# GpSimd makes the coefficients' low part in the second value pass, and twelve row gathers move into that pass

## The edit

The units in the hidden stage go from 96 to 92 and in the first pass from 64 to 56, so that the second pass, which takes what is left, goes from 80 to 92. In the second pass (g of 128 and up) the low part of the coefficients is computed by GpSimd, ahead of the gather of that step; in the first pass it stays with VectorE. The semaphore for it is split into one for each pass.

```diff
-HIDDEN_UNITS, FIRST_PASS_UNITS = 96, 64
+HIDDEN_UNITS, FIRST_PASS_UNITS = 92, 56
...
+        c_ready = [sem("c_ready_dve"), sem("c_ready_pool")]
...
+        def wait_c(engine, g):
+
+            engine.wait_ge(c_ready[g // KEYS], g % KEYS + 1)
+
+        def split_c(engine, namespace, g):
+            s = g % VB
+            engine.wait_ge(c_split, g + 1)
+            namespace.tensor_tensor(c_lo[:, s], coef[:, s], c_hi[:, s].bitcast(F32), ALU.subtract).then_inc(c_ready[g // KEYS], 1)
...
             @block.gpsimd
             def _(pool):
                 for g in range(STEPS):
+                    if g >= KEYS:
+                        split_c(pool, nc.gpsimd, g)
                     sparse.gather(pool, used[g])
                     if g < len(scatters):
                         scatter.issue(pool, scatters[g])
...
                     split_v(g)
-                    split_c(g)
+                    if g < KEYS:
+                        split_c(dve, nc.vector, g)
                     if g == KEYS:
                         dve.wait_ge(consts_landed, 32)
                         add_h(dve, 0)
                     if g >= 2:
                         sparse.add(dve, used[g - 2])
                     sparse.dot(dve, used[g])
```

More of the change, by code:

```diff
@@ L1982, in value_phase @@
         g_landed, h_landed, v_landed = ([sem(f"{n}_landed{u}") for u in range(VB)] for n in "ghv")
-        v_split, v_ready, gated, c_split, c_ready, v_done = (
-            sem("v_split"), sem("v_ready"), sem("gated"), sem("c_split"), sem("c_ready"), sem("v_done"))
+        v_split, v_ready, gated, c_split, v_done = sem("v_split"), sem("v_ready"), sem("gated"), sem("c_split"), sem("v_done")
+        c_ready = [sem("c_ready_dve"), sem("c_ready_pool")]
         consts_landed, y_landed, added = sem("consts_landed"), sem("y_landed"), sem("added")
@@ L2068, in _ @@
                         if g >= VB:
-                            sp.wait_ge(c_ready, g - VB + 1)
+                            wait_c(sp, g - VB)
                         sp.dma_start(coef[:, s], t["hidden"][j, :, tok]).then_inc(h_landed[s], 16)
@@ L2112, in _ @@
                         pe.wait_ge(v_ready, g + 1)
-                        pe.wait_ge(c_ready, g + 1)
+                        wait_c(pe, g)
                         for b in range(PASS_TILES):
@@ L2151, in multiply @@
                     nc.vector.tensor_tensor(coef[:, s], coef[:, s], gate[:, s], ALU.mult).then_inc(gated, 1)
[L2153 to L2156, removed]
                 multiply(0)
```

## What the kernel has to compute

```python
def peer_rows(xr, wq, k1, k2, u_tab, v_tab):
    ...
    u_sel = jnp.take(u_tab, expert, axis=0)
    act = jax.nn.gelu(jnp.einsum('lhkd,ld->lhk', u_sel, xr).astype(f32), approximate=False)
    coef = (gate * act).astype(xr.dtype)
    return jnp.einsum('lhk,lhkd->ld', coef, jnp.take(v_tab, expert, axis=0))
```

## The kernel as it stood

| | |
|---|---|
| time, median of three | 3498.38 us (3496.54 to 3509.26) |
| profiled execution | 3499.79 us, span 3498.0 us |
| busy over the span | TensorE 91%, VectorE 70%, GpSimd 52%, ScalarE 31% |
| mean granted TensorE clock | 0.955 |
| first value pass, 2500 to 2600 us | TensorE 100.00 us busy (443 products), VectorE 77.13, DMA share 0.99, 358 GB/s |
| second value pass, 3200 to 3300 us | in the rows below (433 products) |
| GpSimd, subtraction of 128x1024 in earlier stages | 2,412 to 2,686 ns each |
| ScalarE in the second pass | coefficients' high part 516 ns, GELU 203 ns, gate 295 ns |

### Its profile

The page is one execution under the profiler, slowest core; times in us unless marked ns, Lnnn a source line. Parts: engine busy times, 40 slices in busy tenths (PEclk is TensorE's granted clock), DMA queues, the critical chain, the costliest instruction groups (busy, mean ns, idle before and its releaser), DMA issues. The chain is left out here.

```text
span 3498.0 us, 47647 instructions
## 1 busy us (share of the span) xinstructions
PE 3182.9 (91%) x16719; PEld 2796.1 (80%) x16719; DVE 2443.6 (70%) x5656; ACT 1077.6 (31%) x2014; POOL 1809.8 (52%) x1506
## 2 busy tenths in 40 slices
PE   4999768888989989989999299997999999989998
PEld 3999654444789989989999299996888888768776
DVE  3930745545358899958886177775878888989995
ACT  3321224444222211112221133332444444534443
POOL 4883147800060037777886478775878884222210
PEclk9999858899999999999999699998999999999999
DMA  4795248801288055559998399998999998999994
GB/s 169 288 335 195 98 152 315 313 32 56 84 336 338 30 167 178 168 188 312 308 299 273 116 355 383 387 381 294 356 366 364 361 352 326 401 389 403 401 374 166
DMA packets 302598, 945.33 MB, mean 270 GB/s; under 512 B 56736, under 2 KB 158240, under 8 KB 253760
## 3 DMA queue, kind: packets, MB, share of 16 engines
q1 hardware_dynamic: 197760, 457.69, 37.1%
q0 software_dynamic: 102912, 478.63, 36.9%
q10 hardware_dynamic: 1728, 6.49, 0.5%
HBM read 742.76 MB, written 199.45 MB: 269 GB/s over the span
## 5 line engine op out<-in xcount | busy, mean ns | idle before, releaser
L1632 POOL DMA_INDIRECT scratch_gates<-routes_merged,routes_at x768 | 947.8, 1234 | 506.2 <-DVE route_wide_buf L1883 257.5
L2121 PE MATMUL val_acc<-n_hi 128*128 128x512 f32 x1536 | 602.3, 392 | 43.5 <-DVE n_lo L2156 41.7
L2122 PE MATMUL val_acc<-n_lo,n_hi 128*128 128x512 f32 x1536 | 599.7, 390 | 0.0
L2123 PE MATMUL val_acc<-n_hi,n_lo 128*128 128x512 f32 x1536 | 599.5, 390 | 0.0
L1679 POOL DMA_INDIRECT sparse_rows<-in_uv_rows,routes_at x256 | 356.5, 1393 | 408.8 <-DVE mixed L1713 358.4
L1549 PE MATMUL route_hidden<-n_hi,route_u_both 128*128 128x384 f32 x1280 | 435.7, 340 | 27.0 <-DMA route_u_both<-scratch_u_split 18.0
L1690 DVE CUSTOM_DVE_ANT_0 sparse_rows<-sparse_rows,mixed 128x1024 f32<-128x1024 f32 x288 | 350.0, 1219 | 121.0 <-DMA sparse_rows<-in_uv_rows,routes_at 108.6
L1550 PE MATMUL route_hidden<-n_lo,route_u_both 128*128 128x384 f32 x1280 | 434.4, 339 | 0.0
L1713 DVE SCALAR_TENSOR_TENSOR mixed<-sparse_rows,sparse_coef,mixed 128x1024 f32<-128x1024 f32 x288 | 364.2, 1281 | 68.1 <-ACT sparse_coef L1704 67.8
L2121 PEld LDWEIGHTS val_acc<-n_hi 128*128 128x128 f32 x1536 | 289.5, 188 | 114.1 <-DVE n_lo L2145 47.3
L2145 DVE TENSOR_TENSOR n_lo<-val_v_raw,n_hi 128x1024 fp32r<-128x1024 f32 x256 | 312.1, 1219 | 93.1 <-ACT n_hi L2093 93.0
(11 more groups left out here) (300 smaller groups left out, 5941.6 us busy)
## 6 DMA issues: line engine op xcount, KB each, us to landing
val_v_raw<-in_v_rows SPq DMA_DIRECT2D x256, 512.0 KB, 6.6
route_u_both<-scratch_u_split SPq DMA_DIRECT2D x160, 512.0 KB, 5.5
scratch_gates<-mixed POOLq DMA_DIRECT2D x96, 512.0 KB, 51.9
val_gate<-scratch_gates SPq DMA_DIRECT2D x256, 192.0 KB, 6.9
val_coef<-scratch_hidden SPq DMA_DIRECT2D x256, 192.0 KB, 7.2
scratch_u_split<-inproj_u_both POOLq DMA_DIRECT2D x40, 1024.0 KB, 5.1
scratch_u_split<-sb_u_both POOLq DMA_DIRECT2D x40, 1024.0 KB, 5.2
scratch_hidden<-route_hidden_out SPq DMA_DIRECT2D x160, 192.0 KB
```

The costliest lines, as they stand in the source:

```text
L1632: pool.indirect_dma_start(self.t["gates"].rearrange("c r (l o) -> (c r l) o", o=1), bass.IndirectOffsetOnAxis(ap=self.routes.at[:, i, slot ...
L2121: nc.tensor.matmul(out, c_hi[:, s, tok], v_hi[:, s, to], start=(j == 0), stop=False)
L2122: nc.tensor.matmul(out, c_hi[:, s, tok], v_lo[:, s, to], start=False, stop=False)
L2123: last = nc.tensor.matmul(out, c_lo[:, s, tok], v_hi[:, s, to], start=False, stop=(j == KEYS - 1))
```

## On the chip

Slower: a run takes 5.0% more time than it did.

The changed kernel takes 3674.9 us (median of three, 3674.83 to 3684.57) against 3498.38 us: a ratio of 1.0497, interval 1.0475 to 1.0519, or 176.5 us more. The direction was forecast and about half of the size; the measured time lies within the stated range, near its upper end.

A forecast was written before the change was run, and what follows sets the result against it. DMA queues were taken to pace the second pass; a new GpSimd loop, 5.1 us a step against 4.33, adds 83 us, partly replacing 31 us of gathers, plus a few for hand-offs, with 5 us credited: 3585 us, range 3515 to 3680.

The forecast's parts named there:

- direction: Whole kernel: slower by over 0.5%, chance 0.88; faster by over 0.5%, 0.06; within 0.5%, 0.06.
- the moved gathers: Second value pass: 12 more gathers of 1.05 MB, 12.6 MB at 400 GB/s, cost 31 us more.
- which wait holds GpSimd: Second pass: GpSimd waits for ScalarE's high part of step g before issuing that step's gather, formerly only for a row buffer.
- predicted loop: Second pass: dot, activations, high part, coefficients, GpSimd subtraction and gather landing close over two steps: 13.3 us, 6.6 a step.
- the order on GpSimd: Second pass: later gather issue costs 83 us over 108 gathering steps, some replacing the 31 us of added transfers.
- the 6.5 guessed: Second pass: a gather's landing, 8.9 us before, guessed at 6.5 with the queues less full.
- the predicted sum: Second pass: the two-step loop with shorter landings, less 7% for steps without gathers, about 5.1 us a step against 4.33.
- taking the subtraction off VectorE gained nothing: VectorE loses 0.55 us in 128 steps, 70 us, regains 30 us of row pairs, but waits for transfers anyway.
- The stages ahead: First pass and hidden stage lose 12 gathers; TensorE is 100% busy there, so only 5 us credited.
- the subtraction's own time: GpSimd, second pass: about 1.0 us per subtraction, estimated from 2.4 us for 1,024 columns.
- the two engines slow each other: Rival from the experiments, not the prediction: VectorE and GpSimd slow each other when computing at the same time; no chance given.

## Review

### Why the direction was right, and the size half of what was measured

The kernel went from 3498.38 to 3674.9 us because GpSimd's subtraction was placed behind a gather that waits for a row buffer. With the subtraction alone moved to GpSimd, and every unit (a gather with its work on the other engines) left in its old stage, the kernel took 4.3% more than before (3658.24 us, a single run) with the subtraction where it was put, and 0.31% more (interval 0.16 to 0.46) when the gathers came three places later in GpSimd's list. With twelve units moved into the second pass as well it was 4.97% and 1.00%. At either setting the place in the list is 4.0 points of the ratio, about 140 us. The other part is the moved gathers: alone, with the subtraction left on VectorE, they cost 1.19% (0.92 to 1.45), about 42 us. Together these are some 182 us, near the 176.5 measured.

**The step that failed: which wait holds GpSimd.** The prediction said that GpSimd issues its gathers some four steps ahead of use, and that after the change the gather of step g would be held up by ScalarE's high part of that step, land late, and make VectorE's dot product wait, in a loop over two steps: 6.6 us a step, or 5.1 with shorter landings, 83 us in all. That loop doesn't close over two steps. The routing stage issues five gathers before the first dot product:

```python
if j == SPARSE_FROM:
    sparse.gather(pool, BUFS)
...
if n >= BUFS:
    pool.wait_ge(self.consumed, n - BUFS + 1)
```

From then on the gather at place g of GpSimd's list is not for the unit of step g but for one five units later, and it refills the very buffer whose unit is dotted in step g and added in step g+2. The predicted loop then runs over some eight steps (an estimate: 92 units in 108 steps make five units six steps, and two more for the rest), and its 13.3 us are less than 2 us a step. So GpSimd arrives early and waits for VectorE. Before the change that wait held nothing else up. After it, the subtraction of step g+1 stood behind it and could not run before VectorE's add in step g+2, although its input was ready: GpSimd idled 1.9 us in all ahead of these subtractions from 2960 to 3560 us. TensorE waited 136.8 us for that subtraction in the same stretch, and the coefficient's buffer came free so late that its reload closed a loop of two steps: 11.93 us on the chain of waits, 5.97 a step, against the 4.06 that TensorE's products of a step take when it is always busy.

That the order on GpSimd would cost more than the moved gathers was forecast rightly. That the measured time still lies in the stated range is luck: with the landing that was then measured, 7.7 us in place of the 6.5 guessed, the predicted sum would have come to 5.6 us a step (13.3 less 1.2 is 12.1, over two steps, less 7%; with 6.5 for the landing that is the 5.1), near the measured 5.70, by a loop that did not set the pace.

Three things in the traces speak against the predicted loop. VectorE's dot product on the gathered rows had no idle time ahead of it, 0.0 us, in the stretches of the second pass read before and after. Gathers moved three places later brought the ratio to the kernel before from 1.0497 down to 1.0100, not up. And the profile of before already named the wait; this is the gather's row by line from 2960 to 3380 us (busy, mean ns, idle before, releaser):

```profile
L1679 POOL DMA_INDIRECT sparse_rows<-in_uv_rows,routes_at x64 | 98.2, 1534 | 274.5 <-DVE mixed L1713 274.5
```

Of 420 us GpSimd sat 274.5 idle ahead of this gather, all of it until VectorE's add. An engine with so much idle time looks free to take work, but idle time of an engine that runs its list in order is free only ahead of the wait, not behind it. The Trainium skill, page "Perfetto Trace Analysis", section "Tensor Engine Instruction (MATMUL, LD_WEIGHTS)", says that VectorE, ScalarE and GpSimd take their work strictly first in, first out; the trace agrees: the subtraction at 3214.43 us started 0.02 us after the gather's end, and no subtraction passed a waiting gather.

**Right in outcome, its reason only in part shown: taking the subtraction off VectorE gained nothing.** The forecast was that 0.55 us a step taken off VectorE is worth nothing, as it waits for the coefficients' load. With the order mended and the units in their old stages the kernel is 0.31% slower, not faster, at 395 GB/s and a DMA share of 1.02. But VectorE did not get lighter there: its weighted add took 1,837 ns instead of 1,277 and the coefficient product 765 instead of 554, and it was 94.17% busy from 3200 to 3300 us where it had been 91.57. So what less work on VectorE would bring was not measured. That the pass waits for its transfers rests on the DMA share of 1.03 before the change and on the 44.6 us in 420 that VectorE then waited for the coefficients' load.

**Right in kind, somewhat small: the moved gathers.** Forecast were 31 us, 12.6 MB at 400 GB/s; measured 42 us (32 to 51), with a mean rate of 386 GB/s where it was 400; why the rate fell is open. The stages ahead gave back 1.1 us, not 5: TensorE was 100% busy in the first pass before the change (2500 to 2600 us) and after it.

**Right: the subtraction's own time.** About 1.0 us was forecast, 1,018 ns measured.

**A rival that is real but second: the two engines slow each other.** VectorE's V subtraction rose from 1,217 to 1,452 ns in the mean and the coefficient product from 554 to 837. But with the subtraction still on GpSimd, the gathers three places later and the units in their old stages, all but 0.31% came back, though the add and the product were stretched there too. Only where the loop was opened by two more coefficient buffers, with the order on GpSimd kept, did this set the pace: the V subtraction took 2,221 ns, VectorE was 98.41% busy, and the time stayed at 3563.32 us.

### What to carry to other kernels

Before moving work to an idle engine, read what ends its idle time, and put the work ahead of that wait, not behind it: an instruction placed after a wait inherits that wait, and so does everyone who waits for the instruction. Count how far a prefetch really runs ahead of its use, from the first issue on, as the place in the list need not be that of the unit it fetches. And where all engines and queues fall below full at once, look for a loop: its length on the chain of waits, divided by the number of steps it spans, is the time of a step.

### What was not expected of the hardware

When GpSimd's subtraction and a VectorE instruction with two inputs overlap, one or both stretch. From the timeline of the run with six coefficient buffers (start, duration, engine):

```profile
3214.68 1.70 POOL L1679 DMA_INDIRECT sparse_rows<-in_uv_rows,routes_at  x1 [3.03 <-DVE mixed L1713]
...
3215.95 2.55 DVE L2156 TENSOR_TENSOR n_lo<-val_v_raw,n_hi 128x1024 fp32r<-128x1024 f32 x1
3216.41 1.01 POOL L2001 TENSOR_TENSOR n_lo<-val_coef,n_hi 128x384 fp32r<-128x384 f32 x1
```

VectorE's 1.22 us became 2.55, 1.33 more, while GpSimd's 1.01 stayed as it was. With the gathers three places later GpSimd's subtraction follows a wait for ScalarE, and both sides paid:

```profile
3208.78 1.22 DVE L2160 TENSOR_TENSOR n_lo<-val_v_raw,n_hi 128x1024 fp32r<-128x1024 f32 x1
...
3209.50 1.36 POOL L2002 TENSOR_TENSOR n_lo<-val_coef,n_hi 128x384 fp32r<-128x384 f32 x1 [2.07 <-ACT n_hi L2105]
3209.91 2.03 DVE L1714 SCALAR_TENSOR_TENSOR mixed<-sparse_rows,sparse_coef,mixed 128x1024 f32<-128x1024 f32 x1
```

V's subtraction on VectorE began first, at 3208.78, and kept its 1.22 us; GpSimd's, begun while it ran, took 1.36 us instead of 1.01, and the weighted add, begun while that one ran, 2.03 instead of 1.28. The Trainium skill, page "SBUF — State Buffer", section "Who interferes with whom", says that an instruction of VectorE with two inputs in SBUF contends with one of GpSimd that reads it, and that the order of issue decides which of the two is held up. The second stretch agrees with both. The first agrees with the contention and leaves the order open: VectorE's subtraction began 0.46 us before GpSimd's and was the one to stretch, but GpSimd was then still in its gather, which ended 0.03 us before its own subtraction began.
